# A decoder block on eight cores: two attention units share the arriving x tiles, and the recurrence of the own rows goes by tiles of 512 rows with the merge between its steps

**Trace summary.** How to read it: one execution, slowest core, us unless ns; L and a number is a source line. 1 busy time by engine, 2 the same in 40 slices (tenths; PEclk the granted TensorE clock), 3 DMA queues, 4 the chain that set the end, 5 groups by cost and what they waited for, 6 DMA issues and landing times.

```text
span 1243.1 us, 24310 instructions; the slowest of 8 cores (1235.2 to 1243.1 us)
## 1 busy us (share of the span) xinstructions
PE 1086.7 (87%) x7712; PEld 557.9 (45%) x7712; DVE 829.2 (67%) x1078; ACT 568.0 (46%) x764; POOL 242.4 (20%) x265
## 2 busy tenths in 40 slices
PE   3669999988999899899899978688886999999980
PEld 1345465635464555464454643233332444444430
DVE  0245585696675795936886856988988336666676
ACT  2216555564635565537366446487686211111100
POOL 2233321223313222412132311110002000000011
PEclk8879999998999998999899989899998999999996
DMA  9994543423524334423253351261114501111121
GB/s 150 193 169 112 113 123 79 79 81 88 149 59 111 77 99 92 138 44 90 62 141 94 102 85 30 47 110 28 20 21 71 149 1 35 69 68 69 68 102 68
DMA packets 62282, 108.29 MB, mean 87 GB/s; under 512 B 8272, under 2 KB 36048, under 8 KB 62160
## 3 DMA queue, kind: packets, MB, share of 16 engines
q0 software_dynamic: 25168, 36.00, 19.6%
q1 hardware_dynamic: 36992, 70.74, 18.3%
HBM read 118.99 MB, written 8.39 MB: 102 GB/s over the span
## 4 chain that ended last, share of the span: by engine, by line
PE 54%; DVE 17%; issue 12%; DMA 9%; ACT 5%; SPq 1%; DVEq 1%; POOL 1%; POOLq 0%; ACTq 0%
PE pA L483 17%; DMA s_wbf<-s_arena 6%; PE pB L483 4%; PE pA L592 4%; DVE s_arena L876 3%; PE pT L483 3%; DMA s_XT<-xT 3%; DVE s_arena L846 3%; PE pSS L516 2%; PE pT L592 2%; PE pSS L686 2%; PE pY L686 2%; DVE s_arena L966 2%; PE pT L646 2%; PE pB L646 2%
## 5 line engine op out<-in xcount | busy, mean ns | idle before, releaser
L1115 POOL TENSOR_TENSOR s_arena<-s_arena 128x512 f32<-128x512 bf16 (+1 forms) x120 | 158.2, 1318 | 363.9 <-ACT s_arena L748 205.1
L483 PE MATMUL pA<-s_XT,s_wbf 128*128 128x512 bf16 x840 | 202.9, 388 | 20.8 <-DMA s_XT<-xT 17.8
L846 DVE TENSOR_TENSOR s_arena<-s_wbf,s_arena 128x512 f32<-128x512 bf16 (+1 forms) x120 | 91.1, 759 | 108.0 <-DMA s_wbf<-s_arena 105.0
L483 PEld LDWEIGHTS pA<-s_XT,s_wbf 128*128 128x128 bf16 x840 | 81.1, 101 | 127.4 <-issue 46.7
L722 ACT ACTIVATE s_arena<-pSS 128x1024 bf16<-128x1024 f32 x96 | 98.3, 1023 | 82.1 <-PE pSS L529 81.6
L859 DVE TENSOR_TENSOR s_arena<-s_arena 128x512 bf16<-128x512 f32 (+1 forms) x120 | 113.4, 945 | 20.2 <-DVE s_arena L846 17.3
L483 PE MATMUL pA<-s_XT 128*128 128x512 bf16 x512 | 118.2, 385 | 8.9 <-ACT s_arena L811 8.9
L483 PE MATMUL pT<-s_XT,s_wbf 128*128 128x512 bf16 (+1 forms) x416 | 100.6, 386 | 9.8 <-DVE s_arena L908 4.9
L483 PE MATMUL pB<-s_XT,s_wbf 128*128 128x512 bf16 x368 | 91.5, 393 | 8.6 <-DMA s_XT<-xT 4.8
L819 ACT ACTIVATE s_wbf<-pA,s_cst 128x512 f32<-128x512 f32 x32 | 22.0, 687 | 156.9 <-PE pA L483 156.9
L592 PE MATMUL pA<-s_wbf,s_XT 128*128 128x128 bf16 x1160 | 81.7, 234 | 13.4 <-DVE s_arena L908 10.2
(11 more groups left out here) (183 smaller groups left out, 1829.4 us busy)
## 6 DMA issues: line engine op xcount, KB each, us to landing
s_arena<-tab SPq DMA_DIRECT2D x68, 512.0 KB, 4.3
s_wbf<-win POOLq DMA_DIRECT2D x64, 256.0 KB, 4.9
s_wbf<-s_arena SPq DMA_DIRECT2D x232, 64.0 KB, 2.2
s_XT<-xT POOLq DMA_DIRECT2D x8, 1024.0 KB, 16.2
s_arena<-xres SPq DMA_DIRECT2D x16, 512.0 KB, 3.5
y<-s_arena SPq DMA_DIRECT2D x16, 512.0 KB, 2.7
s_XT<-win POOLq DMA_DIRECT2D x16, 256.0 KB, 5.8
s_arena<-wlp POOLq DMA_DIRECT2D x8, 256.0 KB, 6.9
```

Source lines behind the costliest of these rows:

```text
L483: ins = pe.matmul(dst, lhsT=w[:, 128 * kc:128 * kc + 128], rhs=mov(kc), start=(kc == 0), stop=(kc == 7))
L846: dve.tensor_tensor(out=t2[:, 0:cols], in0=ks[i % NKS][:, 0:cols], in1=TB[p % NTB][:, 512 + c0:512 + c0 + cols], op=ALU.mult).then_inc(s_t ...
L1115: pool.tensor_tensor(out=t1[rope % NT1][:, 0:cols], in0=kn[rope % NKN][:, 0:cols], in1=TB[p % NTB][:, c0:c0 + cols], op=ALU.mult).then_inc ...
```

**Starting point.**

- time, median of 3 runs (lowest to highest): 1244.92 us (1240.84 to 1291.06)
- the profiled execution: 1244.69 us; span of the profiled core 1243.1 us
- busy over the span: TensorE 1086.7 us (87%), VectorE 829.2 (67%), ScalarE 568.0 (46%), GpSimd 242.4 (20%)
- DMA: weights and x (software queue) / rest (hardware queue): 36.00 MB, 19.6% / 70.74 MB, 18.3% of the engines' time
- TensorE idle in 0 to 93 us / 730 to 979 us: 41 us / 53 us
- swap copies for the rotary step: 232 of 64 KB, median 2.2 us from issue to landing

**Task.**

```python
proj = x @ w_in[l] + b_in[l]                       # 1024 -> 9216 columns
q, k, v, g_attn, u_lru, g_lru, gate_logits = jnp.split(proj, SPLIT_POINTS, axis=-1)
# branch A: rotary q/k, banded causal attention in three groups
# (window, dilation) = (128,1), (512,4), (2048,16), combined by softmax denominators
y_a = (attn * jax.nn.silu(g_attn)) @ w_attn_proj[l]
# branch B: conv of width 4, then a gated linear recurrence along the sequence
u = causal_depthwise_conv(u_lru, conv_w[l], conv_b[l])
h = rg_lru(u, ...)                                 # h_t = a_t h_(t-1) + mult_t * (i_t * u_t)
y_b = (h * jax.nn.silu(g_lru)) @ w_lru_proj[l]
gates = jax.nn.sigmoid(gate_logits).reshape(B, S, 2, D)
merged = gates[:, :, 0] * y_a + gates[:, :, 1] * y_b
out = merged @ w_out[l] + b_out[l]
x = layer_norm(DEEPNORM_ALPHA * x + out, ln_gain[l], ln_bias[l])
```

**Change tried.** Three parts belong together. In the schedule, the projections of k and q of units 0 and 1 (and unit 0's gate) go tile by tile of x; then come the halo columns, unit 0's values, and unit 0's attention steps among unit 1's five value slots. The own rows' recurrence takes all eight channel chunks of one tile of 512 rows before the next tile, with the carried state and the convolution's last three columns kept per chunk. From its step 14 on, the merge tiles (`A`, `B`: gate logits, `y`, `w`: the two branch projections, `m`: their gated sum) and the output tiles (`o`, then layer norm) stand between its steps, with PSUM banks of their own. For this the weight chunks of `u`, `z`, `A`, `B` are fetched again for every tile, the diagonal matrices of the convolution are built for every tile by GpSimd instead of every fourth by VectorE, and the projection weights of the merge are placed where the halo's x was. The output ring has 3 rows of buffers instead of 4.

```diff
+FIRST_MERGE = 14
 def schedule():
-    for u in range(12):
-        slots = unit_slots(u)
+    both = [slot for j in range(4) for u in range(2) for slot in unit_slots(u) if slot[0] != "v" and slot[3] == 4 + j]
+    both += [slot for u in range(2) for slot in unit_slots(u) if slot[0] != "v" and slot[3] < 4]
+    both += [slot for slot in unit_slots(0) if slot[0] == "v"]
+    units = [(None, both), (0, [slot for slot in unit_slots(1) if slot[0] == "v"])] + [(u - 1, unit_slots(u)) for u in range(2, 12)]
+    for inner, slots in units:
...
-    first, pitch = 18.2, (at - 16.0) / 32
+    first, pitch = 26.2, (at - 24.0) / 32
...
-    base = at + 3.0
-    for s in range(42):
...
+    step = lambda s: at + 3.0 + 4 * s
+    for s in range(40):
+        b = step(s)
         if 0 <= s - 1 < 32:
+            ev.append((b, ("c", 31 + s)))
         if s < 32:
+            ev += [(b + 0.2, ("u", 32 + s)), (b + 0.6, ("dp", 32 + s))]
+        if 0 <= s - 6 < 32:
+            ev += [(b + 0.4, ("h", 26 + s)), (b + 0.45, ("z", 26 + s)), (b + 0.7, ("g", 26 + s))]
         if 0 <= s - 2 < 32:
+            ev += [(b + 0.8, ("r", 30 + s)), (b + 0.9, ("i", 30 + s)), (b + 1.0, ("e", 30 + s)), (b + 1.6, ("ic", 30 + s))]
...
+    for t in range(32):
+        b, b1, b2 = step(FIRST_MERGE + t), step(FIRST_MERGE + t + 1), step(FIRST_MERGE + t + 2)
+        ev += [(b + 0.3, ("A", t)), (b + 1.1, ("B", t)), (b + 1.5, ("y", t)), (b + 2.0, ("w", t)), (b1 + 0.5, ("m", t))]
+        if t == 7:
+            ev.append((b, ("res", 0)))
+        if t >= 8:
+            o = t - 8
+            ev += [(b + 2.2, ("o", o)), (b1 + 0.52, ("ys", o))]
+            if o % 2:
+                ev += [(b1 + 0.54, ("bn", o // 2)), (b1 + 1.35, ("res", o // 2 + 1)), (b2 + 1.3, ("nrm", o // 2))]
+def chan(t):
+    return (t // 4, t % 4) if t < 32 else ((t - 32) % 8, (t - 32) // 8)
...
     if e[0] in "uz":
-        return (40 if e[0] == "u" else 48) + (e[1] // 4) % 8, e[1] // 32
+        ch, j = chan(e[1])
+        return (40 if e[0] == "u" else 48) + ch, j + 1 if e[1] >= 32 else 0
+    if e[0] in "AB":
+        return (56 if e[0] == "A" else 64) + e[1] % 8, e[1] // 8 + 1
...
             load(0)
             load_x(4)
-            load(1)
-            load(2)
+            for i in range(1, 5):
+                load(i)
             load_x(5)
...
+                if kind == "dp":
+                    ch = chan(e[1])[0]
+                    pool.wait_ge(s_pj, pj("c", e[1] - 1))
+                    for tap in range(4):
+                        pool.tensor_scalar(out=DG[:, 128 * tap:128 * tap + 128], in0=ident, scalar1=col(C_CW + ch * 4 + tap),
+                                           scalar2=None, op0=ALU.mult).then_inc(s_dp, 1)
...
-                    if t:
+                    if t >= 32:
+                        dve.wait_ge(*state(t))
+                        first = hin[:, ch:ch + 1]
...
+                    elif t >= 32 and j < 3:
+                        dve.wait_ge(s_h, t + 1)
+                        dve.tensor_copy(out=hin[:, ch:ch + 1], in_=ICs[:, 512 * q + 511:512 * q + 512]).then_inc(s_hi, 1)
```

More of the change, by code:

```diff
@@ L54, in schedule @@
             ev.append((float(at + i), slot))
-            if u:
-                ev += [(at + i + 0.1, ("step", u - 1, k)) for k in range(9) if k * n // 9 == i]
+            if inner is not None:
+                ev += [(at + i + 0.1, ("step", inner, k)) for k in range(9) if k * n // 9 == i]
         at += n
     ev += [(at + 2.0 * k, ("step", 11, k)) for k in range(9)]
-    first, pitch = 18.2, (at - 16.0) / 32
+    first, pitch = 26.2, (at - 24.0) / 32
     for t in range(32):
@@ L91, in schedule @@
+    b = step(FIRST_MERGE + 32) + 1.4
+    for tt in range(12, 16):
+        ev += [(b, ("o", 2 * tt)), (b, ("o", 2 * tt + 1))]
+    b = step(FIRST_MERGE + 33) + 0.4
+    for tt in range(12, 16):
+        ev += [(b + 1, ("ys", 2 * tt)), (b + 1, ("ys", 2 * tt + 1)), (b + 1, ("bn", tt))]
+        if tt < 15:
+            ev.append((b + 1, ("res", tt + 1)))
+        ev.append((b + 1, ("nrm", tt)))
     return [e for _, e in sorted(ev, key=lambda pe: pe[0])]
 EV = schedule()
-PEKINDS = "skqvucriz"
+PEKINDS = "skqvucrizABywo"
@@ L96, with banks @@
 SLOTS = [e for e in EV if e[0] in PEKINDS]
-LAST_STEP = EV.index(("step", 11, 8))
-N_PJ3 = sum(e[0] in PEKINDS for e in EV[:LAST_STEP])
-AT = {e[:2]: n for n, e in enumerate(SLOTS) if e[0] in "ucriz"}
+AT = {e[:2]: n for n, e in enumerate(SLOTS) if e[0] in "ucrizAByw"}
+def banks():
+    out, m, size = [], 0, 4
+    for e in SLOTS:
+        if e[0] == "o":
+            size = 3
+            out.append(3 if e[1] < 24 else (3, 2, 0, 1, 6, 7, 4, 5)[e[1] - 24])
+        elif e[0] in "AByw":
+            out.append(4 + "AByw".index(e[0]))
+        else:
+            out.append(m % size)
+            m += 1
+    return out
@@ L103, in chunk_of @@
+BANK = banks()
+BEFORE, _user = [], {}
+for _n, _b in enumerate(BANK):
+    BEFORE.append(_user.get(_b, -1))
+    _user[_b] = _n
+def chan(t):
+    return (t // 4, t % 4) if t < 32 else ((t - 32) % 8, (t - 32) // 8)
 def chunk_of(e):
@@ L120 @@
         _last[_key] = _n
-_rings = ([], [], [])
+_count, _held, _uses = [0, 0, 0, 0], {5: -2}, {}
 for _key in sorted(_first, key=lambda key: _first[key]):
[L123 to L128, removed]
+    _r = 2 if _key[0] == "bd" else 3 if _key[1] else 1 if 40 <= _key[0] < 48 else 0
+    _b = ((0, 1, 2, 3), (4,), (6, 7), (4, 0, 1, 2, 3, 5))[_r][_count[_r] % (4, 1, 2, 6)[_r]]
+    if _r == 0:
+        _b = _count[0] if _count[0] < 5 else (_count[0] - 5) % 4
+    _count[_r] += 1
+    _uses[_b] = _uses.get(_b, 0) + 1
+    BUF[_key] = (_b, _uses[_b])
+    LOADS.append((_first[_key], _b, _key, _held.get(_b, -1)))
+    _held[_b] = _last[_key]
 PIECES, PIECE, PLAST = [], [], []
@@ L139 @@
         PLAST[-1] = len(PIECE)
-UPIECE = [min(p for p, e in zip(PIECE, [e for e in SLOTS if e[0] in "kq"]) if e[1] == u) for u in range(12)]
+_kq = [e for e in SLOTS if e[0] in "kq"]
+VBAT = [3, -1] + [min(p for p, e in zip(PIECE, _kq) if e[1] == u) + 3 for u in range(2, 12)]
 def build():
@@ L271, in build @@
         BD = [cv.bf16(256) for _ in range(2)]
-        set0 = [cv.f32(2048) for _ in range(3)]
+        As, Ms, ICs = [cv.f32(2048) for _ in range(3)]
         cv = Carver(4096)
[L274 to L278, removed]
         thb = [cv.bf16(512) for _ in range(2)]
         zh = [cv.f32(512) for _ in range(2)]
-        assert cv.off <= 20480
+        HGv = [cv.bf16(8 * 512).rearrange("p (k t) -> p k t", k=8) for _ in range(2)]
@@ L282, in build, with u_at @@
+        def u_at(t):
+            return UO + 512 * (t % 4) if t < 32 else UO + 520 * (t % 3)
         edge = sb("edge", [128, 32], BF16)
         hin = cst2[:, D_TMP:D_TMP + 8]
-        WG = lambda i: XTv[:, i // 2, 1024 * (i % 2):1024 * (i % 2) + 1024]
-        cv = Carver()
[L288 to L298, removed]
+        WAP = lambda kc, dc: XTv[:, kc // 2, 1024 * (kc % 2) + 128 * dc:1024 * (kc % 2) + 128 * dc + 128]
+        WLP = lambda kc, dc: XTv[:, 2 + kc // 2, 1024 * (kc % 2) + 128 * dc:1024 * (kc % 2) + 128 * dc + 128]
@@ new lines, in build @@
+        th = [[cv.f32(512) for _ in range(2)] for _ in range(2)]
+        MGv = [cv.bf16(8 * 512).rearrange("p (k t) -> p k t", k=8) for _ in range(2)]
+        NROW = 3
+        row = [cv.f32(1024) for _ in range(NROW)]
+        bc2 = cv.f32(1024)
+        assert cv.off <= 20480
+        cv = Carver()
+        WO1 = cv.bf16(4096)
+        bcb = [cv.f32(1024), cv.f32(1024), bc2]
+        WO = lambda kc: XTv[:, 6 + kc // 2, 1024 * (kc % 2):1024 * (kc % 2) + 1024] if kc < 4 else WO1[:, 1024 * (kc - 4):1024 * (kc - 4) + 1024]
@@ L299, in build @@
+        lnb = CB[:, B_PM:B_PM + 96].bitcast(F32)
         stats = [lnb[:, 24 * i:24 * i + 12] for i in range(2)]
         mv = [lnb[:, 24 * i + 12:24 * i + 24] for i in range(2)]
-        YA, YB, OUT = [pX, pS[0]], [pY, pS[1]], [(pB[:, 0:512], pT32)]
-        TAIL = [(pB[:, 0:512], pT32), (pA[0][:, 0:512], pA[1][:, 0:512]), (pX[:, 0:512], pY[:, 0:512]), (pS[0][:, 0:512], pS[1][:, 0:512])]
-        d_wg = [sem("d_wg%d" % i) for i in range(8)]
         d_wap = sem("d_wap")
@@ L363, in build @@
         d_bc = [sem("d_bc%d" % i) for i in range(3)]
-        d_row = [sem("d_row%d" % i) for i in range(4)]
-        d_y = [sem("d_y%d" % i) for i in range(4)]
+        d_row = [sem("d_row%d" % i) for i in range(NROW)]
+        d_y = [sem("d_y%d" % i) for i in range(NROW)]
         s_xb = sem("s_xb")
@@ L379, in build @@
         N_V = sum(e[0] == "v" for e in SLOTS)
-        ROPES = [sum(e[0] in "kq" and e[1] <= u for e in SLOTS) for u in range(12)]
+        ROPES = [1 + max(i for i, e in enumerate([e for e in SLOTS if e[0] in "kq"]) if e[1] <= u) for u in range(12)]
         VS = [sum(e[0] == "v" and e[1] <= u for e in SLOTS) for u in range(12)]
@@ L399, in done_c, with edge_in, state @@
             return (s_ca, t + 1) if t < 32 else (s_c, t - 31)
[L401 to L405, removed]
+        def edge_in(t):
```

(128 more changed lines are left out.)

353 lines of the change are left out of this document (116 added, 237 removed).

**Effect.** Run time went down by 1.3%.

The changed kernel takes 1224.64 us (median, 1223.61 to 1225.81) against 1242.88 us before (1240.56 to 1291.06); the ratio is 0.9865 with a 95% interval of 0.9845 to 0.9885. The profiled execution's slowest core spans 1223.6 us. Some executions run some per cent longer while the cores of a die show a lower granted clock (one of the four before, at 1291.06 us, and four of the six of the run with one wait less in SyncE's queue); the ratios leave these out.

What follows compares the result with a forecast made beforehand. TensorE was taken as the bound, starved in the first 93 us and idle 53 us from 730 to 979 us, where VectorE paces the recurrence. 1245 - 5 (start) - 28 (idle filled) + 8 (stalls) = 1220 us, range 1192 to 1248.

Steps and rivals of the forecast that it cites:

- 5 us gained at the start: First 93 us, where TensorE starves: reordering units 0 and 1 gives each x tile five projections instead of three, credited 5 us.
- 28 us of TensorE's idle time filled behind the attention: From 730 to 979 us TensorE idles 53 us; 28 us of these are filled with merge matmuls.
- 8 us given back by stalls: Joint part of recurrence and merge: runs near TensorE's pace, but stalls in the fixed order give back 8 us.
- the favoured one: Whole kernel: the outcome class faster by over 2%, given chance 0.48.
- the end, last 46 us: End of the kernel: the tail of 43 us, with 29.5 us of VectorE, was to stay.
- the steps that run alone: First 14 recurrence steps, not interleaved with the merge: they keep about 25 of TensorE's 53 us of idle time.
- The joint steps: Recurrence with merge: 58 matmuls, 12.4 us of TensorE, against 10.8 to close to 12 us of VectorE per full step.
- The way to lose that was named: Joint steps: 128 weight loads instead of 32, or VectorE-TensorE lockstep, stretch each by 2 us, about 1262 us; slower had chance 0.11.
- the 9 us gap before the merge: End of the own rows' recurrence: a gap of 9 us, taken as the time while weights land.

**Why the prediction was nearly right, and where it missed.**

The forecast was 1220 us from a sum of three terms: 5 us gained at the start, 28 us of TensorE's idle time filled behind the attention, 8 us given back by stalls. Measured were 1224.64 us. That is 1.35% faster, inside the stated range of 1192 to 1248 us, but in the class "within 2%" (chance 0.41) and not in the favoured one (0.48).

**The main cause: TensorE's idle time in the recurrence was filled with merge matmuls.** Both kernels do the same TensorE work behind the attention: the recurrence of the own rows, then (before) or between its steps (after) the merge of the two branches and the output. Here is the busy time by engine in three stretches from the last softmax exponential on, before (core 5) and after (core 1); the first column after the length is TensorE:

```profile
756.50:840.00 83.50, 62.47 (x278) 26.24 (x276) 71.22 (x94) 55.14 (x75) 13.26 (x25) 0.93 0.44 72
840.00:961.00 121.00, 95.71 (x415) 41.05 (x416) 106.39 (x155) 89.51 (x122) 11.08 (x21) 0.94 0.21 31
961.00:1243.10 282.10, 250.33 (x1147) 112.56 (x1145) 171.84 (x244) 43.98 (x64) 13.96 (x16) 0.95 0.22 71
sum 486.60, PE 408.51 PEld 179.84 DVE 349.45 ACT 188.63 POOL 38.30; mean PE 136.17 PEld 59.95 DVE 116.48 ACT 62.88 POOL 12.77
```

```profile
756.90:840.00 83.10, 58.19 (x232) 22.88 (x231) 66.27 (x98) 45.48 (x60) 56.06 (x92) 0.88 0.94 166
840.00:961.00 121.00, 119.47 (x555) 53.97 (x553) 82.65 (x137) 67.30 (x92) 58.12 (x98) 1.00 0.69 105
961.00:1223.60 262.60, 230.25 (x1055) 103.00 (x1053) 206.40 (x296) 79.24 (x109) 78.21 (x114) 0.96 0.56 119
sum 466.70, PE 407.92 PEld 179.84 DVE 355.33 ACT 192.01 POOL 192.39; mean PE 135.97 PEld 59.95 DVE 118.44 ACT 64.00 POOL 64.13
```

TensorE is busy for 408.5 and 407.9 us, so its idle time explains the difference: 78.1 us (486.6 - 408.5) against 58.8. By stretch the idle time went from 21.0 to 24.9 us up to 840, from 25.3 to 1.5 us up to 961, and from 31.8 to 32.4 us behind it. In the middle stretch TensorE issues 555 matmuls instead of 415 in the same 121 us; of its 25.3 us of idle time before, 8.9 us were one gap ahead of the merge. The same work in the same order by tiles, but with merge and recurrence in separate blocks of eight tiles, took 1283.03 us (3.1% over the kernel before), so the new order and its loads gain nothing in such blocks, and it is the interleaving that gains. The Trainium skill says under "Perfetto Trace Analysis", Optimization Strategy, that where the most contended engine changes over time, interleaving the regimes may help; these rows agree, with 23.8 us won in the stretch in which VectorE had set the pace.

**Two terms were mis-sized by 8 us each and cancel, which is luck.** The last of the three stretches falls into three parts, before (core 5) and after (core 1), in the same columns:

```profile
961.00:980.00 19.00, 19.00 (x84) 8.36 (x83) 8.38 (x12) 4.12 (x6) 0.00 (x0) 0.94 0.99 267
980.00:1197.00 217.00, 215.86 (x1001) 97.65 (x998) 131.06 (x188) 39.86 (x58) 6.04 (x11) 1.00 0.14 49
1197.00:1243.10 46.10, 15.47 (x64) 6.54 (x64) 32.40 (x45) 0.00 (x0) 7.93 (x5) 0.71 0.24 91
```

```profile
961.00:980.00 19.00, 16.28 (x76) 7.22 (x75) 15.06 (x23) 8.15 (x14) 11.08 (x16) 1.00 0.45 69
980.00:1177.00 197.00, 189.99 (x871) 85.25 (x870) 154.03 (x223) 69.71 (x94) 59.76 (x93) 0.99 0.64 128
1177.00:1223.60 46.60, 23.98 (x111) 10.53 (x109) 37.31 (x51) 1.37 (x2) 7.37 (x5) 0.82 0.28 102
```

| term | forecast | measured as TensorE's idle time |
|---|---|---|
| idle time filled, up to 961 us | 28 us gained | 19.9 us gained (46.3 to 26.4) |
| stalls, 961 us to the last 46 us | 8 us lost | 8.6 us lost (1.1 to 9.7) |
| the end, last 46 us | unchanged | 8.0 us gained (30.6 to 22.6) |
| sum behind the attention | 20 us gained | 19.3 us gained |

The 28 us were what was left of 53 us of idle time between 730 and 979 us when about 25 us were kept for the steps that run alone. But 6.6 of the 53 us lie before the last exponential (730 to 756.5 us), in the attention, and the change left them at 6.3. And the recurrence steps that run alone, in the stretch up to 840 us, do not keep their idle time, they add to it: 24.9 us instead of 21.0. Why they are slower was not separated. As scheduled they must come first, because the first merge tile's projection of the recurrence (`w`) needs all eight channel chunks of its 512 rows; its gate logits and attention projection do not, and whether these could start earlier was not tried. The end holds 24.0 us of TensorE work in its last 46 us instead of 15.5, where the forecast left it unchanged; what moved the work there was not tested. With each core's own last exponential as the start, the other cores show these three changes within 3 us.

**The joint steps**, in which recurrence and merge run together, were said to run near TensorE's pace, with 10.8 to 12 us of VectorE against 12.4 us of TensorE. They do: TensorE is busy for 119.5 of 121 us up to 961, and a full step, with the output in it, takes 12.5 us where nothing stalls. The 8 us of stalls were put down to the fixed order in general. The profile names one wait: from 961 to 1177 us all of TensorE's 9.7 us are four waits for the diagonal matrices of the convolution, which GpSimd now builds for every tile. Three of them (total us, times, longest), with a fourth of 2.5 us into another bank:

```profile
PE pA L677 <- POOL s_arena L1155: 7.2, 3, 2.7
```

GpSimd's queue holds these four products behind a one-column step of the layer norm, for which it waits 4.6 to 5.0 us on VectorE; then the four take 3.8 to 4.1 us. Other cores show the same four waits. This is read from the trace; no run moved the builds.

**The way to lose that was named, loads of weights for each tile that stretch the joint steps, did not come about.** With only half of each weight chunk fetched the kernel took 1224.77 us, the same. Its grounds were a misreading: the prediction took the 9 us gap before the merge for a wait for weights, and the stretch from 948 to 979 us, with 218 GB/s, as one in which full DMA engines kept TensorE waiting. The gap ended at 958.38 us with ScalarE's release of a PSUM bank, and in the first of the rows above, with DMA at 0.99 and 267 GB/s, TensorE is busy for 19.00 of 19 us.

**The step that failed is the 5 us credited to the start.** They are also the size of the whole miss, 4.6 us. Measured by itself, the sharing of x tiles by two attention units made the kernel 0.3% slower (1247.74 against 1244.27 us), and the rest of the change without it took 1223.43 us. The prediction counted projections per x tile and saw that the swap copies stay slow, but not that the rotary steps hang on two queues that wait in order for x tiles. SyncE issues the first swap copy behind a table load that waits for the second x tile; GpSimd holds the first product of each rotary step behind waits that pace the loads of x. Both waits stand in the kernel before too (GpSimd 40.1 us for x tiles up to 100 us, SyncE 34.7 us up to 130), so they say why the sharing could not gain, not why it lost 3.5 us. GpSimd's timeline of the changed kernel up to 110 us (start, us, what, and in brackets the idle time before it) shows the second:

```profile
40.64 0.94 POOL L1121 DMA_DIRECT2D s_XT<-xT  x1 [8.88 <-DMA s_XT<-xT]
41.60 1.17 POOL L1184 TENSOR_TENSOR s_arena<-s_arena 128x512 f32<-128x512 bf16 x1
49.38 0.94 POOL L1121 DMA_DIRECT2D s_XT<-xT  x1 [6.61 <-DMA s_XT<-xT]
52.02 1.46 POOL L1184 TENSOR_TENSOR s_arena<-s_arena 128x512 f32<-128x512 bf16 x1 [1.71 <-DVE s_arena L891]
```

The Trainium skill calls the queues of ScalarE, VectorE and GpSimd strict FIFO ("PSUM — Partial Sum Buffer", Engine vs sequencer instructions); the trace agrees, the product at 41.60 starts when the x load before it has been issued. With three buffers for k and q, TensorE can run only three rotary steps ahead, so more projections per x tile just meet this limit sooner: 57 matmuls from 31 to 62 us instead of 105, and 17.8 us of waits up to 160 us for ScalarE's copy into these buffers instead of 4.9. Taking away SyncE's wait alone left the time as it was (1222.24 and 1224.58 us), GpSimd's waits alone likewise (1226.30 us), both together gave 1219.76 us, with the last exponential at 745.7 us in the mean of the cores instead of 752.9 (751.3 in the kernel before). Leaving out the swap copies of the two units gave 1221.60 us. After the projections a second cost follows: unit 0's eight attention steps have five value slots between them instead of the fourteen projections of unit 1, and TensorE waits for exponentials, 5.6 us in four waits up to 160 us; no run took this away. So several things hold the start, none of those taken away singly is its cause, and what makes the sharing slower than the old order stays open.

**What to carry to other kernels.**

Where two stages follow each other and different engines set their pace, cut both to the same tile and interleave them; the gain is bounded by the idle time of the engine that is full in the other stage, read stage by stage, less the lead that the first tile needs before the second stage can start. Count only idle time of the stage that the change touches, and not that of its neighbour. Giving an engine more work to hide a load gained nothing here while the helpers of that work (copies, table loads, products on other engines) were queued behind waits for the same load; look for those waits in every queue at once, since removing one alone can show nothing. Work moved to an idle engine stands in that engine's queue as well: ask what is ahead of it there.

**What was not expected of the hardware.**

A VectorE product that started while GpSimd ran one of its own took up to more than twice as long. VectorE's timeline of the changed kernel up to 110 us shows the same rotary product by itself and behind the GpSimd product that starts at 52.02 in the rows above:

```profile
50.38 0.69 DVE L878 TENSOR_TENSOR s_arena<-s_wbf,s_arena 128x512 f32<-128x512 bf16 x1 [10.21 <-DMA s_wbf<-s_arena]
...
52.39 1.65 DVE L878 TENSOR_TENSOR s_arena<-s_wbf,s_arena 128x512 f32<-128x512 bf16 x1
```

It is 0.69 us alone and 1.65 us when GpSimd's product is under way; two later ones (83.24 and 88.65 us) took 1.65 and 1.25 us, while one that started just before GpSimd's (80.46 us) took 0.69. No run here varied this. Also, one GpSimd build of a 128x128 diagonal took 732 ns in the mean (601 in the median), so the four of each tile take about 3 us of its queue, beside 0.55 us for each DMA of a weight chunk that it issues.
